# Reordering the first 32 token tiles of a hybrid decoder layer, with new places for the gate weights and for the first recurrence step

## The chip, the cores and the metric

The kernel runs on the 8 cores of one Trainium2 chip. Each core takes one of the 8 sequences of the batch and does the whole layer for it, and the cores share no data. The metric is the device time of the slowest core in microseconds. For each version several executions are timed, and one more execution is profiled; every row of a trace below comes from that profiled execution.

## The reference, cut to what matters

One decoder layer over x of shape (8, 4096, 1024), float32. Attention has 8 heads of 64, key blocks of 256 and the 3 best past blocks for each query; the recurrent branch is 1024 wide, the MLP 4096.

```python
h = rmsnorm(x, norm1_w)
q, k, v, xr, yr, ga, gr = split(h @ w_in)       # 512 512 512 1024 1024 1024 1024
o_attn = moba_attention(rmsnorm(q), rmsnorm(k), v, rel_bias)
xr = causal_depthwise_conv(xr)                  # 4 taps
r, i = sigmoid(block_diag(xr, w_a)), sigmoid(block_diag(xr, w_i))
a = exp(-8 * r * softplus(-lam))
hr = linear_scan(a, sqrt(1 - a*a) * i * xr)     # along the sequence
o_rnn = hr * gelu(yr)
merged = sigmoid(ga) * (o_attn @ w_proj_attn) + sigmoid(gr) * (o_rnn @ w_proj_rnn)
x = x + merged @ w_out
x = x + square(relu(rmsnorm(x, norm2_w) @ w_ff1)) @ w_ff2
```

## The kernel before, in words

**Three stages.** Tokens come in 32 tiles of 128 (index t) and 8 chunks of 512 (index c, four tiles each). The *front* norms every token tile and makes q, k and v. *Stage B* does the recurrent branch and both gates, chunk by chunk. The last stage does attention, the output projection and the MLP, with the attention units spread among the dense ones. Matmuls are bf16, and nearly all have 128 x 512 outputs.

**How the order comes about.** Every instruction goes through the helper at line 533 (DMAs at 538), which names the tiles that it reads and writes. `Prog.deps` derives the waits from these names, and also from addresses: SBUF is handed out by `alloc` as a stack, and the first use of a tile waits for every reader and writer of older tiles on the same bytes. `Prog.schedule` is a planner with a fixed cost for each operation: it runs the program once on paper and at each step lets each engine take the ready instruction that stands earliest in the text. That fixes each engine's order; on the chip every engine and every DMA queue then runs strictly in it. `keep_busy` puts filler matmuls (line 1448, on `onesf`) where the planner sees TensorE idle for long.

**The front.** `load_x` (624) loads a token tile into one of four `xs` tiles, over SP's queue. `load_w` and `cast_w` (632, 637) load the q, k and v weights as float32 into four `stg` tiles of 1 MB, two for each matrix, and cast them to bf16: the first half on VectorE, the second on ScalarE. `FEn(t)` (697) is the norm: ScalarE squares and sums into `stat`, GpSimd adds EPS and raises to the power -0.5 (`rstd`), VectorE scales into `hb`, TensorE transposes eight times, ScalarE copies the bank to `hT` (six tiles), and SP stores it to `h_s` in DRAM. `FEp(t, j)` (736) is q (j = 0) or k (j = 1): eight matmuls through `FEmm` (718) into a bank of `abank` (1 to 4), ScalarE's square into `sq`, VectorE's reduce into `ssq`, GpSimd's add and power on `ssq`, VectorE's scale into `qa` or `ktm`, four transposes into bank 7, and a copy out: q by VectorE, k by ScalarE. `FEv(t)` (727) is v: eight matmuls and one copy by ScalarE into `vc0` (chunk 0) or into the one staging tile `vst`, which is stored after each fourth tile. The order of the text is at lines 889 to 937: norm of tiles 0 to 3, then q, k and v of these four, then for each t from 4 on the norm of tile t + 1 and q, k, v of tile t. From t = 10 the loop also deals out the units of `attention0` (784, chunk 0's attention). At t = 28 to 31 it calls `RNN(0, [t - 28])` (837), the x and y projections and the convolution of four of the eight channel tiles of chunk 0. GpSimd's DMA queue loads the recurrent weights `wB` on even t from 4.

**Into stage B.** `stageB(s, g)` (1032) does half the channel tiles of chunk s: `RNN`, then the attention gate `GA(s, m)` (968) and, for the chunk before, the recurrent gate `GR(s - 1, m)` (988), with `RNN2` (862: gates, scan and `orn`) between them. The gate weights `wga`, `wgr` and `wpr` (eight matmuls' worth per two m) and `wps` (chunk 0's attention projection, two tiles used in turn) come over GpSimd's DMA queue as float32 and are cast on the way. Their tiles lie on bytes that the front used. Offsets from the start of the front's own tiles: `wqkv0` 0, `wqkv1` 8192, `wqkv2` 16384, `xs` 24576, `hb` 40960, `junk` and `nw` 45056, `sq` 51200, `qa` 55296, `hT` 72768. Before the change `wps` and `oTb` lie on `wqkv1`, `wga0` and `wga1` on `wqkv2`, `wga2` and `wga3` on `xs0` and `xs1`, `wgr0` and `wpr0` on `xs2` and `xs3`. `GA` writes its sigmoid's tanh to `t1_0` and `t1_1` in turn and stores each to DRAM (`t1_s`).

**Into the last stage.** `GR(7, m)` (called from `gate1u`, 1384) uses six tiles in turn (`t6`, 963) and stores each to `rm_s`. Of the last stage's tiles `rl1` (1104, the MLP's relu) lies on `t2_0`, and weight slabs `wsl0` and `wsl1` (1099) lie on `wga`.

## Time and profile before

| | us |
|---|---|
| median of the 3 timed runs | 2297.49 |
| lowest of them | 2292.65 |
| the profiled execution, its own time | 2292.41 |
| its span on the slowest core (core 0) | 2290.9 |
| spans of the 8 cores | 2281.9 to 2290.9 |

The span runs from the first to the last instruction of the slowest core, and 1.5 us of the execution lie around it. TensorE is busy for 2247.7 us of the span, ScalarE for 1331.5, VectorE for 1177.0 and GpSimd for 620.7.

In the rows, PE is TensorE, PEld its weight loads, DVE VectorE, ACT ScalarE, POOL GpSimd and SP SyncE. A name like `s_xs` is the tile `xs`, with the buffer number left out. PEclk is the granted clock of TensorE as a share of 2.4 GHz.

### The profile page before, as it was taken

Reading aid. Unit: us, or ns where it says so; the run is one execution under the profiler, and the core shown is the slowest. Engines: PE = TensorE matmul, PEld = TensorE weight load, DVE = VectorE, ACT = ScalarE, POOL = GpSimd, SP = SyncE. Lnnn points to the kernel's source line nnn. Section 1 sums busy time; section 2 is a strip of 40 time slices with the busy share of each in tenths; the row PEclk is TensorE's granted clock in tenths of the full one; section 3 lists DMA queues with packets and bytes.
Section 4 is the critical chain, followed back from the end, with each engine's and each line's share of the span. In section 5 each row is a group of like instructions: output and inputs, shape, how many; then the busy total and the mean of one; then the engine's idle time right before and its main releaser. Section 6 shows DMA issues by size and latency. Waiting matters only on the chain.

```text
span 2290.9 us, 43788 instructions; the slowest of 8 cores (2281.9 to 2290.9 us)
## 1 busy us (share of the span) xinstructions
PE 2247.7 (98%) x14565; PEld 1101.9 (48%) x14565; DVE 1177.0 (51%) x2198; ACT 1331.5 (58%) x2347; POOL 620.7 (27%) x598
## 2 busy tenths in 40 slices
PE   7999989999999999999999999999999999999999
PEld 3455434444444444554555545555555555554444
DVE  5788588787878774554353343324323423233322
ACT  5676567677676755475647647655656475562111
POOL 5777545444434440010011011102001101111200
PEclk9999999999999999999999999999999999999999
DMA  8877724766754365475455565546645544644543
GB/s 258 242 214 188 147 85 113 132 127 137 132 123 100 120 186 180 153 215 180 150 192 160 163 199 165 166 147 203 183 140 183 175 161 157 190 141 150 172 158 128
DMA packets 139626, 372.98 MB, mean 163 GB/s; under 512 B 14565, under 2 KB 48654, under 8 KB 120464
## 3 DMA queue, kind: packets, MB, share of 16 engines
q1 hardware_dynamic: 133072, 338.20, 46.5%
q0 software_dynamic: 6336, 31.98, 10.2%
q8 instruction: 123, 2.02, 0.4%
q14 instruction: 95, 0.78, 0.1%
HBM read 330.54 MB, written 90.71 MB: 184 GB/s over the span
## 4 chain that ended last, share of the span: by engine, by line
PE 89%; DMA 3%; issue 3%; DVE 2%; POOL 2%; ACT 1%; SPq 0%; DVEq 0%; POOLq 0%; ACTq 0%
PE bank L533 89%; POOL s_ssq L533 1%; DMA t_s<-s_t 1%; DMA s_qT<-s_mskT 1%; DMA outT<-s_x1T 1%; DMA s_xs<-x 1%; DMA s_wga<-wr_p 0%; DMA rm_s<-s_t 0%; DVE s_ssq L533 0%; DVE s_xr L533 0%; DVE s_cv L533 0%; POOL s_rstd L533 0%; DVE s_t L533 0%; SPq L538 0%; DVE s_hb L533 0%
## 5 line engine op out<-in xcount | busy, mean ns | idle before, releaser
L533 ACT ACTIVATE s_PT<-bank 128x512 bf16<-128x512 f32 (+1 forms) x1120 | 578.5, 566 | 298.6 <-PE bank L533 212.7
L533 PE MATMUL bank<-s_h2T,s_wsl 128*128 128x512 bf16 x2048 | 526.2, 379 | 0.0
L533 PE MATMUL bank<-s_uT,s_wsl 128*128 128x512 bf16 x2048 | 512.7, 379 | 0.1
L533 PEld LDWEIGHTS bank<-s_Vr,s_PT 128*128 128x128 bf16 x4144 | 267.7, 97 | 253.3 <-issue 10.0
L533 PE MATMUL bank<-s_qT,s_kTr 80*128 80x512 bf16 (+1 forms) x1120 | 362.4, 364 | 2.7 <-DMA s_qT<-s_mskT 2.7
L533 ACT ACTIVATE s_rl<-bank 128x512 f32<-128x512 f32 x256 | 152.8, 597 | 267.0 <-PE bank L533 253.5
L533 PE MATMUL bank<-s_Vr,s_PT 128*128 128x65 bf16 x4144 | 304.4, 193 | 3.6 <-ACT s_PT L533 3.6
L533 PEld LDWEIGHTS bank<-s_h2T,s_wsl 128*128 128x128 bf16 x2048 | 191.3, 98 | 173.7 <-issue 0.8
L533 PEld LDWEIGHTS bank<-s_uT,s_wsl 128*128 128x128 bf16 x2048 | 185.1, 98 | 168.0 <-issue 2.6
L533 DVE TENSOR_TENSOR s_uT<-s_rl 128x512 bf16<-128x512 f32 x176 | 123.2, 700 | 262.5 <-ACT s_rl L533 262.1
L533 DVE TENSOR_TENSOR s_x1T<-bank,s_x1T 128x512 f32<-128x512 f32 x128 | 88.3, 691 | 310.7 <-PE bank L533 310.2
L533 POOL TENSOR_TENSOR s_uT<-s_rl 128x512 bf16<-128x512 f32 x80 | 83.5, 1044 | 604.6 <-ACT s_rl L533 604.6
L533 PE MATMUL bank<-s_wqkv,s_hT 128*128 128x512 bf16 x768 | 188.2, 385 | 1.6 <-ACT s_hT L533 1.2
L533 DVE TENSOR_TENSOR bank<-bank,s_BT 128x256 f32<-128x256 f32 (+1 forms) x312 | 111.7, 377 | 138.8 <-PE bank L533 137.7
L533 DVE SCALAR_TENSOR_TENSOR s_cv<-s_xr,s_pvec,s_cv 128x512 f32<-128x512 f32 x192 | 164.4, 922 | 1.2 <-ACT s_cv L533 0.6
L533 POOL TENSOR_TENSOR s_orn<-s_ii,s_gq 128x512 bf16<-128x512 f32 x64 | 115.6, 1817 | 115.5 <-DVE s_ii L533 115.4
L533 POOL TENSOR_TENSOR s_ss<-s_ss,s_sqt 128x512 f32<-128x512 f32 x48 | 60.9, 1269 | 277.1 <-ACT s_sqt L533 275.0
L533 PE MATMUL bank<-s_mT,s_wo 128*128 128x512 bf16 x512 | 134.0, 379 | 1.4 <-DVE s_x1T L533 1.0
L533 POOL TENSOR_TENSOR s_mT<-s_t1r,s_rmr 128x512 bf16<-128x512 f32 x28 | 36.4, 1299 | 351.1 <-DVE s_t1r L533 297.4
L533 PE MATMUL bank<-s_hTb,s_wx 128*128 128x512 bf16 x512 | 122.9, 384 | 4.1 <-ACT s_t L533 4.1
L533 PEld LDWEIGHTS bank<-s_qT,s_kTr 80*128 80x128 bf16 x1120 | 104.7, 98 | 41.3 <-issue 4.7
L533 PE MATMUL bank<-s_orn,s_wpr 128*128 128x512 bf16 x512 | 122.1, 380 | 1.0 <-POOL s_orn L533 0.9
(145 smaller groups left out, 2825.4 us busy)
## 6 DMA issues: line engine op xcount, KB each, us to landing
s_wsl<-wff_s SPq DMA_DIRECT2D x128, 1024.0 KB, 5.3
s_xs<-x SPq DMA_DIRECT2D x32, 512.0 KB, 6.6
t_s<-s_t SPq DMA_DIRECT2D x64, 256.0 KB, 6.5
wff_s<-wff_p POOLq DMA_DIRECT2D x16, 1024.0 KB, 16.5
s_x1T<-xT SPq DMA_DIRECT2D x64, 256.0 KB, 4.2
outT<-s_x1T SPq DMA_DIRECT2D x64, 256.0 KB, 4.8
s_rmr<-rm_s SPq DMA_DIRECT2D x56, 256.0 KB, 4.6
s_t1r<-t_s SPq DMA_DIRECT2D x56, 256.0 KB, 3.9
```

What stands on the lines that cost most here:

```text
L533: return P.add(eng, lambda e, m=meth, kw=kw: getattr(e, m)(**kw), reads, writes, cost=c_, lat=lat, fam=fam, tag=tag or (writes[0] if write ...
```

## The change

The front's first eight tiles go through in three passes, v first, then q, then k, and no longer four tiles at a time; `load_w` takes the matrices in the order v, q, k, after the first four token tiles; the first half of the casts of q and k moves from VectorE to GpSimd; `hT` copies of tiles 0 to 3 move from ScalarE to VectorE, and q's copies of tiles 0 to 11 from VectorE to ScalarE; two more `hT` tiles (`hTe`) hold eight tiles at once; their stores (`HST`) wait for the cast of q's weights; six banks in place of four serve the three passes. From tile 8 on the norm runs two tiles ahead. The v staging tile is doubled (`vst2`). `RNN(0, ...)` comes at t = 26 to 29 and `RNN2(0, 0)` at t = 31, and the last step of `RNN2` becomes `RNN3`, which runs in stage B. `wga` lies on `xs0` to `xs3`, `wps` (now four tiles) on `junk`, `nw` and `sq0`, `oTb` on `hb`, `wgr0` and `wpr0` on `wqkv2`; `wgr` and `wpr` 1 to 3 are issued after the two halves of stage B's first step. For chunk 0 `GA` writes to the six tiles of `t6` in turn. In the last stage `wsl0` now lies on `wgr0` and `wpr0`, `wsl1` and `wsl2` on `wga`, and `rl1` on `mst`.

```diff
+        vst2 = alloc("vst2", [NH, VW], BF16)
+        hTe = [alloc("hTe%d" % i, [8, 128], BF16) for i in range(2)]
...
+        NE = 8
+        def hslot(t):
+            i = t if t < NE else (t - NE) % NHT
+            return (hT[i], "hT%d" % i) if i < NHT else (hTe[i - NHT], "hTe%d" % (i - NHT))
+        WORD = (2, 0, 1)
...
-                op(("vector", "scalar")[i], ("tensor_copy", "copy")[i], ["stg%d" % g], ["wqkv%d:%d" % (j, i)], out=wqkv[j][:, 4 * i:4 * i + 4, :], in_=stg[g])
+                w_ = WORD[j]
+                op(("gpsimd" if j else "vector", "scalar")[i], ("tensor_copy", "copy")[i], ["stg%d" % g], ["wqkv%d:%d" % (w_, i)], out=wqkv[w_][:, 4 * i:4 * i + 4, :], in_=stg[g])
...
-        load_w(0)
         for t in range(1, NXS):
             load_x(t)
-        load_w(1)
-        cast_w(0)
+        load_w(0)
...
-        abank = ring([1, 2, 3, 4])
+        abank0 = ring([1, 2, 3, 4])
+        ebank = ring([1, 2, 3, 4, 5, 6])
...
+            if t < 4:
+                op("vector", "tensor_copy", ["B%d" % b], [hk], out=h_, in_=bankb[b].rearrange("p (a b) -> p a b", a=8, b=128))
+                return
             op("scalar", "copy", ["B%d" % b], [hk], out=h_, in_=bankb[b].rearrange("p (a b) -> p a b", a=8, b=128))
-            dma("sync", h_s[t], h_, "h%d" % (t % NHT), [hk], ["h_s%d" % t])
+            if t >= NE:
+                HST(t)
+        def HST(t):
+            h_, hk = hslot(t)
+            dma("sync", h_s[t], h_, "st_" + hk, [hk], ["h_s%d" % t], extra=P.after("wqkv0:1") if t < NE else ())
...
-            v_, vk = (vc0, "vc0") if c == 0 else (vst, "vst")
+            v_, vk = (vc0, "vc0") if c == 0 else ((vst2, "vst2"), (vst, "vst"))[c % 2]
...
+        def RNN3(c, g):
+            for ct in range(NR * g, NR * g + NR):
+                r = ct % NR
+                so = (c * 8 + ct) % NORN
                 op("gpsimd", "tensor_tensor", ["ii%d" % r, "gq%d" % r], ["orn%d" % so], out=orn[so], in0=ii[r], in1=gq[r], op=ALU.mult)
         for t in range(4):
             FEn(t)
-        for t in range(4):
+        cast_w(0)
+        for t in range(4, NE):
+            load_x(t)
+        for j in (1, 2):
+            load_w(j)
+        for t in range(NE):
+            FEv(t)
+            if t + 4 < NE:
+                FEn(t + 4)
+        cast_w(1)
+        for t in range(NE):
             FEp(t, 0)
+            HST(t)
+        load_x(NE)
+        cast_w(2)
+        for t in range(NE):
             FEp(t, 1)
+            if t in (1, 5):
+                FEn(NE + t // 5)
...
+        for t in range(NE, NT):
+            if t + 2 < NT:
+                FEn(t + 2)
...
-            if t >= 28:
-                RNN(0, [t - 28], rbank)
+            if 26 <= t < 30:
+                RNN(0, [t - 26], rbank)
+            if t == NT - 1:
+                RNN2(0, 0, rbank)
...
+        gatew(0)
+        for p in range(4):
+            wga.append(alloc("wga%d" % p, [8, 256], BF16))
+        baseD = cur[0]
         oTb = alloc("oTb", [4, CH], BF16)
-        wps = [alloc("wps%d" % i, [4, 256], BF16) for i in range(2)]
+        wps = [alloc("wps%d" % i, [4, 256], BF16) for i in range(4)]
...
-            op("scalar", "activation", ["B%d" % b, "hbias"], ["t1_%d" % s], out=t1[s], in_=bankf[b], func=AF.Tanh, scale=0.5, bias=hbias[:, m, 2:3])
+            ta, tk = (t1[s], "t1_%d" % s) if c > 0 else t6[m % 6]
+            op("scalar", "activation", ["B%d" % b, "hbias"], [tk], out=ta, in_=bankf[b], func=AF.Tanh, scale=0.5, bias=hbias[:, m, 2:3])
...
+        WGR(0)
...
+                    if s + g > 0:
+                        RNN2(s, g, dbank)
+                    RNN3(s, g)
+            if s == 0:
+                for p in ((1,), (2, 3))[g]:
+                    WGR(p)
...
-        wsl = [alloc("wsl%d" % i, [4096], BF16) for i in range(2)]
+        wsl2 = alloc("wsl2", [4096], BF16)
+        wsl = [alloc("wsl%d" % i, [4096], BF16) for i in range(2)] + [wsl2]
...
-        rl.append(alloc("rl1", [CH], F32))
         t1r = [alloc("t1r%d" % i, [CH], F32) for i in range(2)]
         rmr = [alloc("rmr%d" % i, [CH], F32) for i in range(2)]
+        rl.append(alloc("rl1", [CH], F32))
```

## Rows read from the trace of the kernel before

**Rows 1.** The page's 40 equal slices of the span: TensorE busy and granted clock.

```profile
PE   7999989999999999999999999999999999999999
PEclk9999999999999999999999999999999999999999
```

**Rows 2.** Windows: stretch, length, busy PE PEld DVE ACT POOL, PEclk, DMA share, GB/s.

```profile
0.00:17.00 17.00, 13.35 (x50) 5.21 (x50) 7.87 (x19) 5.42 (x7) 4.97 (x8) 1.00 0.81 250
17.00:60.00 43.00, 34.95 (x187) 16.16 (x188) 27.05 (x38) 26.60 (x41) 27.71 (x35) 0.88 0.84 263
...
80.00:255.00 175.00, 169.33 (x1149) 88.91 (x1148) 139.75 (x252) 116.17 (x201) 125.49 (x152) 1.00 0.77 199
255.00:300.00 45.00, 37.56 (x163) 15.98 (x162) 28.16 (x42) 26.22 (x40) 23.82 (x26) 0.92 0.87 166
300.00:340.00 40.00, 38.75 (x179) 17.25 (x178) 29.68 (x44) 27.53 (x42) 16.11 (x13) 1.00 0.19 67
340.00:820.00 480.00, 476.96 (x2197) 214.81 (x2195) 378.62 (x521) 337.48 (x512) 217.05 (x184) 1.00 0.58 126
820.00:900.00 80.00, 75.61 (x403) 34.52 (x402) 43.12 (x72) 41.86 (x67) 21.01 (x16) 0.98 0.63 183
```

**Rows 3.** The same view for the filler matmuls alone (PE, PEld).

```profile
17.00:60.00 43.00, 4.75 (x19) 1.78 (x19) 0.88 0.84 263
...
255.00:300.00 45.00, 2.73 (x8) 0.93 (x8) 0.92 0.87 166
```

**Rows 4.** The chain that ended last, in order of time: start, length, what.

```profile
259.87 10.38 DMA s_wga<-wr_p
...
274.04 16.14 DMA t_s<-s_t
```

**Rows 5.** The same chain between 860 and 900 us.

```profile
879.59 9.63 DMA rm_s<-s_t
```

**Rows 6.** Timeline of TensorE from 26 to 70 us: start, length, what, idle time before.

```profile
29.26 0.38 PE L533 MATMUL bank<-s_identb,s_qa 128*128 128x128 bf16 x4 [2.27 <-DVE s_qa L533]
29.48 5.74 PE L533 MATMUL bank<-s_wqkv,s_hT 128*128 128x512 bf16 x18
...
51.97 0.59 PE L533 MATMUL bank<-s_identb,s_ktm 128*128 128x128 bf16 x4 [3.53 <-DVE s_ktm L533]
```

**Rows 7.** Windows of the q, k and v matmuls and weight casts (PE PEld DVE ACT).

```profile
17.00:60.00 43.00, 27.53 (x100) 10.38 (x101) 2.45 (x2) 3.80 (x2) 0.88 0.84 263
60.00:80.00 20.00, 17.84 (x78) 7.01 (x75) 0.00 (x0) 0.00 (x0) 1.00 0.76 221
80.00:84.00 4.00, 3.60 (x17) 1.48 (x16) 0.00 (x0) 0.00 (x0) 1.00 1.00 189
```

**Rows 8.** DMA queues in the first 30 us: packets, MB, share of 16 engines.

```profile
q1 hardware_dynamic: 1825, 8.58, 89.7%
```

**Rows 9.** Timeline of ScalarE from 0 to 23 us.

```profile
14.22 1.90 ACT L533 CAST s_wqkv<-s_stg 128x2048 bf16<-128x2048 f32 x1 [8.51 <-DMA s_stg<-wqkv_p]
```

**Rows 10.** Groups by form, 0 to 300 us: busy us, mean ns, idle before.

```profile
L533 POOL TENSOR_TENSOR s_ssq<-s_ssq,s_mhalf 128x8 f32<-128x8 f32 x64 | 109.9, 1717 | 7.9
...
L533 POOL TENSOR_SCALAR s_ssq<-s_ssq 128x8 f32<-128x8 f32 x64 | 22.6, 353 | 35.8 <-DVE s_ssq L533 31.2 <-DVE s_xr L533 1.1 <-DVE s_kmBD L533 0.6
...
L533 ACT ACTIVATE s_kstr<-bank,s_qkw 128x512 bf16<-128x512 bf16 x28 | 19.3, 688 | 6.6 <-PE bank L533 6.2
...
L533 POOL TENSOR_TENSOR s_rstd<-s_stat,s_mhalf 128x1 f32<-128x1 f32 x32 | 19.1, 598 | 3.8
```

**Rows 11.** Casts on GpSimd, whole span: ns min/median/max.

```profile
L533 POOL CAST s_cvb<-s_cv x64: 606/1000/1074, 236.8 to 816.7; 128x512 bf16<-128x512 f32 x64
```

**Rows 12.** The v staging tile: idle time before its instructions; landing of its stores.

```profile
  PE bank L533: 13.8, 15
...
DMA to landing us min/median/max: 4.0/4.4/9.4
```

**Rows 13.** Timeline of TensorE from 868 to 900 us.

```profile
890.43 0.33 PE L533 MATMUL bank<-s_Vr,s_PT 128*128 128x65 bf16 x3 [2.38 <-ACT s_PT L533]
```

More of the change, by code:

```diff
@@ L656, in build_nc @@
             op("vector", "memset", [], ["qc0:z"], ap=qc0.rearrange("p (a e) n -> p a e n", e=2)[(1 - h2) * 64:(2 - h2) * 64, :, h2, :], constant=0.0)
-        for v_, vk in ((vc0, "vc0"), (vst, "vst")):
+        for v_, vk in ((vc0, "vc0"), (vst, "vst"), (vst2, "vst2")):
             op("gpsimd", "memset", [], [vk], ap=v_.rearrange("p a b -> p (a b)"), constant=1.0)
@@ L739, in FEp @@
             s = t % 2
-            sk = "ssq%d" % (2 * s + j)
-            ss_ = ssq[2 * s + j]
-            dst, dk = ((qa[s], "qa%d" % s), (ktm[s], "ktm%d" % s))[j]
+            i_, v_, u_ = (t % 4, t % 2, t // 2 % 2) if t < NE else (2 * s + j, j, j)
+            sk = "ssq%d" % i_
+            ss_ = ssq[i_]
+            dst, dk = ((qa[s], "qa%d" % s), (ktm[s], "ktm%d" % s))[u_]
             b = FEmm(t, j)
-            op("scalar", "activation", ["B%d" % b], ["sq%d" % j], out=sq[j], in_=bankf[b], func=AF.Square, scale=DH ** -0.5)
-            op("vector", "tensor_reduce", ["sq%d" % j], [sk], out=ss_, in_=sq[j].rearrange("p (a b) -> p a b", a=8, b=64), axis=AX.X, op=ALU.add)
+            op("scalar", "activation", ["B%d" % b], ["sq%d" % v_], out=sq[v_], in_=bankf[b], func=AF.Square, scale=DH ** -0.5)
+            op("vector", "tensor_reduce", ["sq%d" % v_], [sk], out=ss_, in_=sq[v_].rearrange("p (a b) -> p a b", a=8, b=64), axis=AX.X, op=ALU.add)
             op("gpsimd", "tensor_scalar", [sk], [sk], out=ss_, in0=ss_, scalar1=EPS, scalar2=None, op0=ALU.add)
@@ L768, in FEp @@
             if j == 0:
-                op("vector", "tensor_copy", ["B%d" % b], [qk_], out=q_[:, :, o_:o_ + 128], in_=src)
+                op(*(("scalar", "copy") if t < NE + 4 else ("vector", "tensor_copy")), ["B%d" % b], [qk_], out=q_[:, :, o_:o_ + 128], in_=src)
                 if t % 2 == 1 and c > 0:
@@ L890, in build_nc @@
             FEn(t)
-        for t in range(4):
+        cast_w(0)
[9 more added lines that the diff above has]
+        for t in range(NE):
             FEp(t, 0)
-        cast_w(1)
-        FEn(4)
-        load_w(2)
-        for t in range(4):
+            HST(t)
+        load_x(NE)
+        cast_w(2)
+        for t in range(NE):
             FEp(t, 1)
-        cast_w(2)
-        for t in range(4):
-            FEv(t)
-        for t in range(4, NT):
-            if t + 1 < NT:
-                FEn(t + 1)
+            if t in (1, 5):
+                FEn(NE + t // 5)
+            if t == 3:
+                bias_table(P.after("hTe1"))
+            if t == 5:
+                bias_table1()
+        for t in range(NE, NT):
+            if t in (11, 13):
+                kmeans.pop()()
+            if t + 2 < NT:
+                FEn(t + 2)
             FEp(t, 0)
@@ L927, in build_nc @@
                 at0 = attention0()
-            if t >= 10:
-                for _ in range(2 if t < 24 else 4):
+            if t >= 12:
+                for _ in range(2 if t < 18 else 3):
                     if at0:
@@ L947, in build_nc, with gatew @@
         baseC = cur[0]
+        hTb[2] = alloc("hTb2", [TPC, 8, 128], BF16)
+        wgr = [None] * 4
+        wpr = [None] * 4
+        def gatew(p):
+            wgr[p] = alloc("wgr%d" % p, [8, 256], BF16)
+            wpr[p] = alloc("wpr%d" % p, [8, 256], BF16)
+        gatew(0)
+        for p in range(4):
+            wga.append(alloc("wga%d" % p, [8, 256], BF16))
+        baseD = cur[0]
         st.append(contextlib.ExitStack())
         oTb = alloc("oTb", [4, CH], BF16)
-        wps = [alloc("wps%d" % i, [4, 256], BF16) for i in range(2)]
+        wps = [alloc("wps%d" % i, [4, 256], BF16) for i in range(4)]
+        endD = cur[0]
         st.pop().close()
-        cur[0] = baseC
-        hTb[2] = alloc("hTb2", [TPC, 8, 128], BF16)
-        for p in range(4):
-            wga.append(alloc("wga%d" % p, [8, 256], BF16))
-        for p in range(4):
-            for l_, nm in ((wgr, "wgr"), (wpr, "wpr")):
-                l_.append(alloc("%s%d" % (nm, p), [8, 256], BF16))
-        orn += [alloc("orn%d" % i, [CH], BF16) for i in range(8, NORN)]
+        cur[0] = baseD
+        gatew(3)
+        orn += [alloc("orn%d" % i, [CH], BF16) for i in range(8, 12)]
+        assert endD <= cur[0]
+        gatew(1)
+        gatew(2)
+        orn += [alloc("orn%d" % i, [CH], BF16) for i in range(12, NORN)]
         t1 = [alloc("t1_%d" % i, [CH], F32) for i in range(2)]
```

52 lines of the change are left out of this document (23 added, 29 removed).

## The prediction

> **What bounds the kernel now.** The page's slices come first: TensorE is busy nine tenths or more in all slices of 57 us but the first (7) and the sixth (8), and the granted clock has a 9 everywhere [rows 1]; the reader sees there that the early part has most to give. The windows say how much. From 340 to 820 us 2197 matmuls take 476.96 us, 0.217 us each, with 3 us idle [rows 2]: this stretch is bound by TensorE, and the change takes no matmul away. What TensorE loses in the other stretches is idle time, plus fillers, plus half of each microsecond that it spends at 1.2 GHz (a mean clock of 0.88 means 0.24 of the stretch at half speed, so 0.12 of it is lost).
>
> From 17 to 60 us: 43 - 34.95 = 8.1 idle, 19 fillers at 0.217 = 4.1, clock 0.12 x 43 = 5.2; together 17.4 us of 43 [rows 2, 3]. From 255 to 300: 7.4 idle, 8 fillers 1.7, clock 0.08 x 45 = 3.6; together 12.7, and 1.3 more up to 340. From 80 to 255: 5.7 idle in 175. From 820 to 900: 4.4 idle. So the places are the start, the step from the front into stage B, and the step into the last stage.
>
> **The change, part by part.**
>
> *Start, three passes.* A token tile needs 24 matmuls of 512 columns for q, k, v (5.2 us) and 16 transposes; a transpose has a quarter of the columns, so I take 0.054 us each, 0.87 together. Eight tiles: 8 x 6.07 = 48.6 us. Before, the eighth tile's 192nd matmul is done near 84 us: 100 + 78 + 17 are counted by then, with a few counted twice at the edges [rows 7]. Why so late: ScalarE waits in its order for the second weight half until 14.22, casts for 1.9 us, and the first `hT` copy stands behind it [rows 9]; afterwards TensorE waits tile by tile for the q and k chain (2.27 and 3.53 us), and behind such a wait 18 matmuls take 5.74 us instead of 3.9 [rows 6].
>
> After, SP's queue carries the same 6.3 MB first, only with the four token tiles ahead of the v and q weights. At 8.58 MB in 30 us [rows 8] the first 4.2 MB take 14.7 us; I add 3 us, because the first bytes land late (the first 2.6 MB were there at 14.2, not at 9.2 [rows 9]): v's weights are there at 18, cast by 20. v needs no power on GpSimd, so its matmuls can run densely; q's weights follow at about 25, tiles 4 to 7 at 25 to 33, k's weights at 40, always before the backlog of TensorE is used up. From 20 us TensorE has some 47 us of work left: done at 67 if nothing else binds.
>
> GpSimd binds more. Sixteen q and k chains at 1.717 + 0.353 = 2.07 us are 33.1; norms of tiles 4 to 9 at 0.598 + 0.353 are 5.7 [rows 10]; two weight casts come new. No row has this cast; the nearest is 128 x 512 at 0.606 to 1.074 [rows 11], times four 2.4 to 4.3 us. I take 3. The sum is 44.8, of which some 6 lies before the first q chain is ready at 31 (weights 25, cast 3, matmuls and square 3). So 31 + 39 = 70, and 2 for the last scale and transposes: 72. Gain 84 - 72 = **12 us**. Upper end 84 - 67 = 17. Lower end: were TensorE to stay as unproductive as from 17 to 60 now ((43 - 17.4)/43 = 0.6), the 48.6 us would take 81 and the passes end at 101, a loss of 17. I take 12, since the cause of those waits (one tile's chain after another, four banks) is what six banks and four scale tiles take away.
>
> The rows show casts of one shape on GpSimd between 0.606 and 1.074 us [rows 11]. The Trainium skill (GPSIMD Engine Reference, Key points) says that GpSimd shares its SBUF interfaces with VectorE and contends with VectorE instructions that read two SBUF inputs; `hb`'s scaling is one of these. By that rule the casts go to the upper end, 4.3, and the passes end at 74.6 in place of 72 and the sum below comes to 2269.6. The trace agrees that two speeds exist, not with what runs beside them.
>
> *Other moves at the start.* q's copies go to ScalarE, two per tile; the nearest row is 0.688 for a whole 128-partition copy [rows 10], so 1.4 us per tile at most, against VectorE's relief; hidden as long as ScalarE stays under TensorE's 1.95 us per pass (q's square beside it is smaller than 0.688, sum 2.1): worth 0, at worst 8 x 0.15 = 1.2. The GpSimd fill of `vst2` lies before 18 us, where TensorE has no data: 0. The stores `HST` wait for the cast of q's weights at about 28; behind them on SP stand the loads of tiles 8 and on, wanted 40 us later: 0.
>
> *Front from tile 8.* v's staging tile: ScalarE's 13.8 us of idle time before its copies ended on TensorE alone, and a store lands in 4.4 [rows 12], so a second tile is worth 0. Norm two tiles ahead: 0 to 4 of the 5.7 us idle. The recurrence two tiles sooner adds no work but puts ScalarE's and VectorE's share beside q and k; -4 to 0. Together **0**, from -4 to +4.
>
> *Step into stage B.* Now the chain has 10.38 us for the load of `wga` and 16.14 us for a store of `t1` that lands late among the weight loads [rows 4]. Both go. `wga` on `xs` can load once tiles 28 to 31 are normed, at t = 26 to 29; from t = 26 on TensorE has 6 x 6.07 us of q, k, v and 64 x 0.217 of the first projections left, 50 us in all, against four loads at the 10.38 us seen, 42 us, of which the first one is wanted first. `GA(0, 0)` to `GA(0, 5)` each have a tile of their own and wait for no store. On GpSimd's queue the loads wait for `xs`, `junk`, `nw` and `sq`; behind them stand the last tiles' powers, so if ScalarE is late by some microseconds GpSimd is too, and the banks with it: up to 3. `wgr` and `wpr` later: wanted in stage B's second step, over 50 us on; a late one would cost one load, 10.4; I take 0. What is late next is the chain of `RNN2(0, 0)` itself (tanh, exp, sqrt, scan, `orn`), which TensorE covers with eight `GA` units of 12 matmuls, 20.8 us. I leave 3.5 of the 12.7 + 1.3 lost now, gain **10.5 us**. Ends: 0 (a new wait takes it all) and 14.
>
> *Step into the last stage.* `rl1` waits 9.63 us for a store from `t2_0` [rows 5]; ScalarE holds the exponentials back behind it, and TensorE idles 2.38 us and restarts slower [rows 13]. `rl1` on `mst`, long unused, does not wait. `wsl0` now waits for `GR(7, 1)`, over 15 us before its first use: 0. Gain **3 us**; ends 0 and 4.4, all that is idle there.
>
> *Sum.* 12 + 0 + 10.5 + 3 = 25.5. From the profiled execution's 2292.4: **2267 us**. The median of the runs shown is 2297.5, 0.2% higher, so a median of after may stand as much above this.
>
> **Rivals.** *A, the passes gain little.* GpSimd's power is on the critical path now, and 44.8 us of it pile up; if contention makes each chain 2.6 us, 16 x 0.53 = 8.5 us more. For it: GpSimd's rows. Against it: the v pass needs none. Gain 3 in place of 12: 2276. *B, the wait into stage B is replaced* by the scan chain or by GpSimd's blocked queue: gain 3 in place of 10.5: 2274. *C, everything clears*: 17 + 4 + 14 + 4.4 = 39: 2253. Against it: all ends at once. *D, slower.* TensorE works at 1.2 GHz through the passes. Rows: the clock was 0.88 from 17 to 60, and after an idle 2.27 us 18 matmuls took 5.74 us [rows 2, 6]. New idle places are at hand, after the fillers (weights late) and between v and q. At half speed 48.6 us take 97, the passes end at 117 and lose 33; with +13.5 from the other steps the total is +19.5: 2312. It decides from 2 x 25.5 = 51 us at half speed on. Against it: only a quarter of 43 us was slow. The Trainium skill states such a rule (TensorE: Matmul & The Clock Gate, What's actually happening): the throttled state is the default and activity lifts it; the trace agrees in that the low clock follows idle time. *E, it doesn't do what it says*: the planner takes what is ready, so k's and q's passes may mix and `wga` go out late: no gain, 2292.
>
> **How the numbers follow.** Forecast 0.51 (own range 2257 to 2277), A 0.18, B 0.13, C 0.11, D 0.04, E 0.03. The range reaches over A and B and most of C to near E: 2250 to 2290. About 2% (46 us) is what a measurement can tell from no change; only the lower part of C is beyond it on one side, and on the other only a D longer than I priced: faster 0.06, same 0.92, slower 0.02.
>
> **What would show it.** Right: first qkv matmuls near 16 to 20 us, the 192nd near 72, idle under 6 us from 20 to 70 with the clock near 1; no `wga` load and no `t1` store in the chain, `wga` issued before the last q tile; under 5 us lost from the last v matmul on; no `rm_s` piece near 880; from there on the same rows as before, shifted. Wrong: the clock under 0.9 in the passes (D), GpSimd over 90% busy with TensorE waiting for `qa` and `ktm` (A), TensorE waiting for `orn` or `cv` between the front and stage B (B). The forecast fails as a whole if the stretch from 340 us on changes its length.

## The result: half of the forecast gain, and the profile after

| | before | after |
|---|---|---|
| median, us | 2296.04 (2291.42 to 2532.52) | 2284.32 (2279.34 to 2387.57) |
| ratio | | 0.9942, 95% interval 0.9924 to 0.9959 |
| slowest core's span in the profiled execution | 2290.9 | 2277.8 (core 4) |
| spans of the 8 cores | 2281.9 to 2290.9 | 2270.9 to 2277.8 |

The highest times are executions in which the cores of one die ran at a lower granted clock, and the ratio compares the others. It is 13.3 us of the profiled execution's 2292.4, where 25.5 were forecast; its interval lies below 1, so the kernel is faster, by less than 1%. 2279 by the ratio lies in the range (2250 to 2290) and above the forecast's own (2257 to 2277).

The page of the kernel after, 40 slices, answers to [rows 1]: the first slice has 8 in place of 7, the sixth's 8 is gone, and the third (114 to 171 us) has one that it had not.

```profile
PE   8989999999999999999999999999999999999999
PEclk9999999999999999999999999999999999999999
```

Windows of the slowest core after, with the columns of [rows 2].

```profile
17.00:60.00 43.00, 39.32 (x224) 19.09 (x224) 20.16 (x25) 31.66 (x49) 24.28 (x28) 0.96 1.03 317
...
80.00:255.00 175.00, 165.65 (x1099) 86.42 (x1098) 138.03 (x251) 115.20 (x199) 122.20 (x152) 0.98 0.77 186
255.00:300.00 45.00, 40.69 (x190) 18.16 (x188) 31.16 (x50) 29.09 (x45) 23.23 (x25) 0.92 0.75 165
300.00:340.00 40.00, 38.32 (x178) 17.07 (x176) 30.30 (x42) 31.25 (x48) 19.21 (x16) 1.00 0.30 80
340.00:820.00 480.00, 476.59 (x2201) 215.08 (x2199) 376.29 (x516) 337.52 (x512) 215.16 (x183) 1.00 0.53 126
820.00:900.00 80.00, 77.98 (x459) 36.73 (x457) 45.88 (x83) 43.30 (x76) 19.19 (x15) 1.00 0.63 186
```

Against [rows 2] (the slowest core of each): from 17 to 60 us the idle time is 3.7 us in place of 8.1 and the clock 0.96 in place of 0.88; that is the passes. From 80 to 255 it grew, 9.4 idle in place of 5.7, and the clock fell to 0.98. From 255 to 300 it is 4.3 in place of 7.4, but the clock is still 0.92: something new idles there. From 820 to 900: 2.0 in place of 4.4. From 340 to 820 nothing changed, as forecast.

So the passes did gain time, and the front behind them loses more than it did. The same view for the q, k and v matmuls and weight casts of core 4 after, as in [rows 7]: 193 are counted by 75 us, so the eighth tile's last matmul is done near 75, where it was 84.

```profile
17.00:60.00 43.00, 33.78 (x144) 14.04 (x144) 1.22 (x1) 5.70 (x3) 3.78 (x2) 0.96 1.03 317
60.00:75.00 15.00, 11.85 (x49) 4.43 (x48) 0.00 (x0) 0.00 (x0) 0.00 (x0) 1.00 0.94 231
```

Two new waits stand out. The first is ScalarE's, near 165 us. Its timeline on core 4 after, and then TensorE's (start, length, what, idle time before and its releaser):

```profile
163.18 0.62 ACT L533 ACTIVATE s_sq<-bank 128x512 f32<-128x512 f32 x1
168.86 1.06 ACT L533 ACTIVATE s_junk<-s_xs 128x1024 bf16<-128x1024 f32 x1 [5.05 <-DMA s_xs<-x]
...
169.91 0.47 ACT L533 ACTIVATE s_PTa<-bank 128x384 bf16<-128x384 f32 x1
```

```profile
170.53 0.32 PE L533 MATMUL bank<-s_vc,s_PTa 128*128 128x65 bf16 x3 [4.21 <-ACT s_PTa L533]
...
170.86 3.19 PE L533 MATMUL bank<-s_wqkv,s_hT 128*128 128x512 bf16 x7
```

The norm's square (`junk`) of a token tile stands in ScalarE's fixed order ahead of an exponential of `attention0`, and its load has not landed. TensorE idles 4.21 us for the exponential, and then 7 matmuls take 3.19 us, 0.456 each, twice the 0.217 of [rows 2]: the lower clock level. The load itself, in the chain of waits of core 4 after:

```profile
158.57 10.15 DMA s_xs<-x
```

The planner reckons 1.6 us for the bytes and 2 on top. Cores 1, 3, 4 and 6 have this stall in this execution, the others don't; all eight run the same order.

The second is GpSimd's, in the step into stage B. Its timeline on core 4 after:

```profile
269.46 1.04 POOL L533 TENSOR_TENSOR s_rr<-s_aa 128x512 f32<-128x512 f32 x1 [0.47 <-DVE s_aa L533]
283.40 0.57 POOL L538 DMA_DIRECT2D s_wgr<-wr_p  x1 [12.90 <-DMA q_s<-s_qstr]
283.97 0.54 POOL L538 DMA_DIRECT2D s_wpr<-wpr_p  x1
284.51 2.50 POOL L533 TENSOR_TENSOR s_orn<-s_ii,s_gq 128x512 bf16<-128x512 f32 x2
```

The load of a `wgr` tile overwrites the staging of q and waits 12.90 us for the last store from it. The multiplies into `orn` stand behind it, ScalarE's next `gq` waits for them (9.35 us), and TensorE for that. ScalarE's timeline there, and then TensorE's:

```profile
285.94 0.60 ACT L533 ACTIVATE s_gq<-bank 128x512 f32<-128x512 f32 x1 [9.35 <-POOL s_orn L533]
```

```profile
286.79 1.86 PE L533 MATMUL bank<-s_oTb,s_wps 128*128 128x512 bf16 x4 [4.31 <-ACT s_gq L533]
```

The stores were issued between 258 and 270 us among five weight loads of GpSimd's queue; the DMA view of that stretch (KB each, us to landing):

```profile
v_s<-s_vst SPq DMA_DIRECT2D x1, 576.0 KB, 21.4
...
q_s<-s_qstr SPq DMA_DIRECT2D x1, 256.0 KB, 19.2
```

The v staging store took 4.4 us by its median in [rows 12], and 9.4 at most.

### The profile page after: what moved, and what is told of

Read it like the earlier page. It is cut to its first block, busy times and chain, and to the rows that moved or that the text cites. A ratio compares the mean times of both kernels' runs of the same rounds, so it can differ in the third digit from the quotient of the medians.

```text
span 2277.8 us, 43808 instructions; the slowest of 8 cores (2270.9 to 2277.8 us)
## 1 busy us (share of the span) xinstructions
PE 2240.9 (98%) x14559; PEld 1100.7 (48%) x14559; DVE 1170.6 (51%) x2184; ACT 1336.3 (59%) x2359; POOL 622.5 (27%) x601
## 4 chain that ended last, share of the span: by engine, by line
PE 89%; issue 3%; DMA 3%; POOL 2%; DVE 2%; ACT 1%; SPq 0%; DVEq 0%; POOLq 0%; ACTq 0%
PE bank L533 89%; POOL s_ssq L533 2%; DMA s_xs<-x 1%; DMA s_qkcol<-qk_col 1%; DVE s_cv L533 0%; DMA s_x1T<-xT 0%; DMA outT<-s_x1T 0%; DMA s_qT<-s_mskT 0%; SPq L538 0%; DVE s_ii L533 0%; DVE s_x1T L533 0%; DVE s_xr L533 0%; DVE s_t L533 0%; ACT L533 0%; DVE s_ssq L533 0%
## 5 line engine op out<-in xcount | busy, mean ns | idle before, releaser
L533 PE MATMUL bank<-s_wqkv,s_hT 128*128 128x512 bf16 x720 | 176.1, 384 | 1.4 <-DVE s_qa L533 1.2
L533 PE MATMUL bank<-s_hTb,s_wga 128*128 128x512 bf16 x512 | 122.8, 380 | 0.0
```

The costliest lines, as they stand in the source:

```text
L533: return P.add(eng, lambda e, m=meth, kw=kw: getattr(e, m)(**kw), reads, writes, cost=c_, lat=lat, fam=fam, tag=tag or (writes[0] if write ...
```

## The experiments

**The measure.** Times of this kernel move by several microseconds with the core that happens to be slowest, so each stage is also judged by what TensorE loses in it: the stretch's length less what the matmuls that start in it need at 2.4 GHz (0.216 us for 512 columns, 0.056 for 128; fillers count as lost). The table has the mean over the six cores of each profiled execution whose matmul records are complete, the end of the 192nd q, k, v matmul (eighth tile) and of the last one, the median of the eight spans, and the ratio of times to the kernel before, each measured beside it on the same chip. e9 is the kernel after once more: between the two a stage differs by up to 1.0 us before 260 us and by 1.6 from 260 to 300.

| kernel | 0 to 75 | 75 to 140 | 140 to 260 | 260 to 300 | 300 to end | 8th tile | last | median span | ratio (95%) |
|---|---|---|---|---|---|---|---|---|---|
| before | 29.8 | 3.8 | 6.6 | 13.1 | 25.0 | 82.7 | 257.8 | 2287.7 | |
| after | 21.8 | 6.8 | 5.5 | 6.4 | 24.1 | 73.8 | 255.8 | 2273.9 | 0.9942 (0.9924 to 0.9959) |
| e1 | 22.2 | 6.8 | 6.5 | 1.2 | 26.6 | 74.2 | 257.2 | 2270.2 | 0.9933 (0.9897 to 0.9970) |
| e2 | 22.1 | 11.2 | 4.1 | 6.3 | 24.1 | 73.5 | 259.0 | 2277.1 | 0.9923 (0.9894 to 0.9952) |
| e3 | 20.1 | 7.2 | 6.1 | 7.2 | 26.5 | 71.3 | 255.2 | 2277.8 | 0.9947 (0.9909 to 0.9984) |
| e4 | 20.5 | 8.1 | 5.9 | 0.9 | 27.9 | 71.8 | 256.2 | 2273.8 | 0.9916 (0.9884 to 0.9948) |
| e5 | 19.9 | 10.2 | 7.4 | 6.0 | 22.3 | 72.0 | 259.5 | 2275.3 | 0.9944 (0.9927 to 0.9960) |
| e6 | 27.8 | 4.7 | 3.0 | 7.2 | 27.2 | 81.4 | 258.2 | 2278.2 | 0.9938 (0.9919 to 0.9956) |
| e7 | 22.6 | 6.7 | 6.2 | 5.3 | 25.1 | 74.7 | 257.2 | 2274.6 | |
| e8 | 22.6 | 9.8 | 8.1 | 3.4 | 38.2 | 74.6 | 262.5 | 2291.6 | 0.9989 (0.9974 to 1.0003) |
| e9 | 22.8 | 6.7 | 4.5 | 8.0 | 23.4 | 74.8 | 255.8 | 2274.2 | 0.9941 (0.9929 to 0.9954) |
| e10 | 21.8 | 8.2 | 2.0 | 1.6 | 24.6 | 72.0 | 253.7 | 2268.4 | 0.9896 (0.9878 to 0.9914) |
| e11 | 28.3 | 4.7 | 3.1 | 3.8 | 24.7 | 81.9 | 258.7 | 2273.5 | 0.9928 (0.9915 to 0.9942) |
| e12 | 31.6 | 0.3 | 4.1 | 1.8 | 28.8 | 84.5 | 257.7 | 2276.1 | 0.9926 (0.9913 to 0.9940) |
| e13 | 19.7 | 4.2 | 5.5 | 2.7 | 27.4 | 71.8 | 251.2 | 2268.3 | 0.9885 (0.9863 to 0.9907) |
| e14 | 23.2 | 3.1 | 5.7 | 1.5 | 24.6 | 76.6 | 253.8 | 2266.9 | 0.9897 (0.9873 to 0.9921) |

From before to after the first five columns give 8.0 - 3.0 + 1.1 + 6.7 + 0.9 = 13.7 us, the medians of the spans 13.8: the table accounts for the change. All edits below are made to the kernel after.

**e1, the gate loads behind the multiplies.**

```diff
         def WGR(p):
+            late = P.after("orn3") if p else ()
-            dma("gpsimd", wgr[p], ..., [], ["wgr%d" % p])
+            dma("gpsimd", wgr[p], ..., [], ["wgr%d" % p], extra=late)
```

> The loads of wgr and wpr 1 to 3 stand behind the multiplies orn0 to orn3 in GpSimd's order, nothing else is changed. Theory (GpSimd's queue is blocked by the load of wgr2, which waits 12.90 us for the last q stores, and the orn multiplies stand behind it): the wait of ScalarE's next gq for GpSimd (9.3 us at 285.9 in the changed kernel) goes, TensorE's idle 4.31 us at 286.8 and the low clock after it go, the stretch 260 to 300 us has about 2 us idle in place of 4.3 and a clock of 0.96 or more in place of 0.91; the execution becomes 4 to 6 us shorter than the changed kernel's, about 2279. Rival 1 (the scan chain itself is late next): TensorE still idles 3 us or more near 285, now behind the scan on VectorE; 0 to 1 us gained. Rival 2 (the gate weights then come too late): TensorE waits for wgr or wpr near 300 us, up to 10 us lost, no gain.

The loss from 260 to 300 us is 1.1 to 1.3 us on the six cores, in place of 3.7 to 7.8: 5.2 less by the mean, as the theory said. The window of core 4 in e1, to hold against 255 to 300 above:

```profile
255.00:300.00 45.00, 44.62 (x215) 20.15 (x214) 32.42 (x52) 36.78 (x56) 26.38 (x28) 1.00 0.70 146
```

GpSimd's timeline in e1: the multiplies now wait for the scan (`ii`) alone, start 11 and 7 us earlier, and the load follows them. The rival of the scan chain falls, since TensorE covers that wait.

```profile
273.43 3.78 POOL L533 TENSOR_TENSOR s_orn<-s_ii,s_gq 128x512 bf16<-128x512 f32 x2 [4.17 <-DVE s_ii L533]
280.30 3.33 POOL L533 TENSOR_TENSOR s_orn<-s_ii,s_gq 128x512 bf16<-128x512 f32 x2 [3.09 <-DVE s_ii L533]
284.18 0.59 POOL L538 DMA_DIRECT2D s_wgr<-wr_p  x1 [0.55 <-POOL s_orn L533]
```

The time itself can't show it: the interval is wide, and core 5 lost 24 us behind 900 us where the other five lost 9 to 16. Its waits of TensorE from 900 us on in e1:

```profile
PE bank L533 <- DMA s_qT<-s_mskT: 8.6, 4, 3.0
```

That load of the mask, in the last stage, is late on other cores in other executions (core 4 of the kernel after loses 0.8 us for it, core 4 of e9 3.7). It belongs to no part of the change, and here it decides which core is slowest.

**e2, the norm one tile ahead, and e3, the square later in the order.**

```diff
-            if t in (1, 5):
-                FEn(NE + t // 5)
+            if t == 1:
+                FEn(NE)
...
-            if t + 2 < NT:
-                FEn(t + 2)
+            if t + 1 < NT:
+                FEn(t + 1)
```

> The norm runs one tile ahead from tile 9 on, as in the kernel before, in place of two; the loads of the token tiles move with it. Theory (ScalarE's squaring of tile 28 stands too early in its fixed order because of the norm two ahead, and the attention's exponentials stand behind it): the stall of TensorE at 160 to 170 us (4.21 us idle, then half clock; 5 to 7 us on four of the eight cores) goes, 140 to 180 us has 1.5 us idle or less on every core in place of 4.9 on the slowest, and the execution becomes 4 to 6 us shorter on the slow cores, some 2279. Rival 1 (the collision of the x load with a load on GpSimd's queue would have been there anyway): the same stall, at another tile. Rival 2 (the second tile ahead hides something else): the stall goes, but TensorE idles more from 84 to 140 us, waiting for hb, 3 us or more.

```diff
         def load_x(t, extra=()):
-            dma("sync", xs[t % NXS], ..., extra=extra)
+            dma("sync", xs[t % NXS], ..., extra=extra, lat=6000.0 if t > NE else 0.0)
...
-                fin = pipe[e] + 2000.0
+                fin = pipe[e] + 2000.0 + o.lat
```

> The norm stays two tiles ahead; the planner only reckons 6 us more until a token tile's load from tile 9 on has landed, so the squaring stands later in ScalarE's order and the load keeps its place on SP. Theory (the place of the squaring in ScalarE's order is what costs): the wait of ScalarE for x (5.05 us at 163.8 on core 4) falls under 1.5 us on every core, the stall of TensorE at 160 to 170 us goes, 4 to 6 us on the slow cores. Rival 1 (the transfer itself is late for hb, whatever the order): TensorE waits for hb's transposes instead, 3 us or more in the same place. Rival 2 (another instruction of the attention is the late one): the stall stays.

Both take the stall at 165 us away, and neither gains time. In e2 the losses from 75 to 140 us rise from 6.8 to 11.2, in the place and by the size of rival 2 but not waiting for `hb`. TensorE waits for the load of `hk`, and then for a `kstr` that stands behind a square waiting for its token tile, which is rival 1's stall at another tile. TensorE's timeline on core 7 of e2, and then ScalarE's:

```profile
98.89 0.59 PE L533 MATMUL bank<-s_hk,s_Js 128*128 128x512 bf16 x1 [3.41 <-DMA s_hk<-scr_w]
...
122.80 0.58 PE L533 MATMUL bank<-s_identb,s_qa 128*128 128x128 bf16 x4 [3.60 <-ACT s_kstr L533]
```

```profile
120.93 1.06 ACT L533 ACTIVATE s_junk<-s_xs 128x1024 bf16<-128x1024 f32 x1 [4.63 <-DMA s_xs<-x]
```

In e3 ScalarE's wait for `x` falls to 1.5 us at most, as forecast. The loss from 140 to 260 becomes alike on all cores, 5.8 to 6.4 in place of 2.7 to 8.8, and its mean does not fall (6.1 in place of 5.5). On core 1, without the late load, TensorE waits 2.2 us there for `qa`, which waits for GpSimd's power.

**e4, e1 and e3 together.**

> The edits of the two kernels with the gate loads behind the orn multiplies and with the squaring placed later, together. If the two stalls are independent and each costs what the trace shows on the slow cores, 4.3 idle and 3 of the clock in one place, 4 idle and some clock in the other: 8 to 12 us shorter than the changed kernel, 2272 to 2276. If one gives back the other (the same late front is only moved): no more than the better of the two alone.

0.9 us lost from 260 to 300, 5.9 from 140 to 260: the wait at the step into stage B is worth its price, the stall at 165 us is replaced. The forecast of two independent gains fails.

**e5, GpSimd relieved.**

```diff
-            op("gpsimd", "tensor_scalar", [sk], [sk], out=ss_, in0=ss_, scalar1=EPS, ...)
+            op("vector", "tensor_scalar", [sk], [sk], out=ss_, in0=ss_, scalar1=EPS, ...)
```

> The addition of EPS to the sums of squares of q and k moves from GpSimd to VectorE for all tiles (64 instructions of 0.27 us leave GpSimd, 4.3 us of them in the passes). Theory (GpSimd's add and power bound the passes and the tiles behind them: GpSimd is 92% busy from 60 to 100 us, and TensorE loses some 9 us from 60 to 140 against 4 to 5 before): the 192nd q, k, v matmul is done near 71 us in place of 74 to 75, TensorE's loss from 60 to 140 us falls by 3 us or more, 3 to 4 us gained by 140 us. Rival 1 (VectorE, 81 to 87% busy there, is as near its limit): nothing is gained by 140 us, TensorE waits for VectorE's qa and ktm as now. Rival 2 (the tiles' order on ScalarE binds): no change within 1 us.

The theory holds for the passes and no farther. The chain of waits of core 4 after, from 58 to 80 us, runs over the power:

```profile
by line: POOL s_ssq L533 66.8%; issue 29.2%; POOL s_stat L533 2.3%; POOLq L341 1.0%; POOL s_rstd L533 0.9%; POOL s_wx L538 0.4%
```

From 60 to 75 us TensorE of core 4 is busy 14.88 us in e5, where it was 13.60, and the eighth tile is done at 72.0 on the mean. But 75 to 140 loses 10.2. The chain of core 4 in e5 there:

```profile
85.94 11.20 DMA s_xs<-x
```

A token tile takes 11.20 us, ScalarE waits in its order, and TensorE idles 4.15 us at 99 us. Relieving GpSimd alone uncovers the late tile; placing the square later alone (e3) uncovers GpSimd.

**e6, the old start in the changed kernel.**

```diff
-        NE = 8
+        NE = 4
-        WORD = (2, 0, 1)
+        WORD = (0, 1, 2)
...
+        for t in range(4):
+            FEp(t, 0)
+        cast_w(1)
+        FEn(4)
+        load_w(2)
+        for t in range(4):
+            FEp(t, 1)
+        cast_w(2)
+        for t in range(4):
+            FEv(t)
+        FEn(5)
         for t in range(NE, NT):
```

> The start goes back to what it was before the change (four tiles at a time, q then k then v, loads, casts and copies as before, four banks); all else stays as changed: norm two ahead, two v tiles, sooner recurrence, places of the gate weights, relu tile. Theory (the passes gain 9 to 10 us by the eighth tile and some 4 of it are given back up to 140 us by a GpSimd that has fallen behind): the eighth tile is done near 84 us, but the last q, k, v matmul comes only 4 to 6 us later than in the changed kernel, and the time is 4 to 6 us longer, 2288 to 2290. Rival 1 (the passes are worth the 12 us forecast, and the front behind them loses 6 or more for its own reasons, the norm two ahead or the recurrence): 10 us or more longer, 2294. Rival 2 (the start is worth nothing at 260 us, since the front is bound elsewhere): within 2 us.

This is the run that settles the largest term. The eighth tile is done at 81.4, 7.6 us later than after, but the last q, k, v matmul only 2.4 later, and the time is the same (0.9938 against 0.9942). Up to 260 us the losses are 35.5 against 34.1, and with the changed kernel's own front they are 34.0 in e9 and 35.5 in e1 and e7: the passes are worth some 1.4 us, no more than executions of one front differ by, rival 2. Of the 6.1 us that the changed kernel gained by 260, 4.7 are there without them, so they come from the rest of the front, 2.0 of them before 75 us. Windows of core 4 in e6:

```profile
75.00:140.00 65.00, 61.38 (x396) 31.07 (x395) 50.00 (x82) 41.96 (x69) 53.11 (x62) 1.00 1.03 238
140.00:260.00 120.00, 118.71 (x802) 62.28 (x800) 94.87 (x182) 83.47 (x149) 85.31 (x103) 1.00 0.72 164
```

**e7, the relu tile back.**

```diff
+        rl.append(alloc("rl1", [CH], F32))
         t1r = [alloc("t1r%d" % i, [CH], F32) for i in range(2)]
         rmr = [alloc("rmr%d" % i, [CH], F32) for i in range(2)]
-        rl.append(alloc("rl1", [CH], F32))
```

> The relu tile rl1 goes back to its place ahead of t1r and rmr; the order of t6 and all else stay as changed. Theory (the change of place and the new order of t6 took away a wait for a store of about 3 us): a wait of ScalarE for a store of rm_s near 870 us, as in the kernel before, TensorE idles 2 to 2.5 us there, 820 to 900 us loses 8 us in place of 5. Rival (the wait was hidden on most cores, or the new order of t6 alone takes it away): 820 to 900 us loses 5 us as now, 0 to 1 us longer.

`rl1` lies on `t2_0` again, and the wait doesn't return: the slowest wait of ScalarE for a relu bank from 860 to 895 us (core 1 of e7) is for TensorE.

```profile
ACT s_rl L533 <- PE bank L533: 1.7, 3, 1.2
```

820 to 900 loses 4.7 us by the mean, as in the kernel after (6.7 before). The change also turns the order of `t6` round: `t2_0`, which had `GR(7, 0)` and `GR(7, 6)`, now has `GR(7, 2)` alone and is stored early. That is enough by itself; the move of `rl1` is worth nothing beside it. No ratio came of its timed runs.

**e8, the planner told that all DMAs are slow.**

```diff
-                fin = pipe[e] + 2000.0
+                fin = pipe[e] + 6000.0
```

> The gate loads stand behind the orn multiplies, and the planner reckons 4 us more for every DMA to land (6 in place of 2 us on top of its transfer); nothing else. Theory (what is left of the losses between 84 and 300 us comes of instructions that stand in a fixed order in front of others and wait for DMAs which land later than planned): ScalarE's 5.05 us for the token tile of tile 28, the 2.7 and 2.5 us of other cores and the loss from 140 to 180 us go, 4 us or more gained on the slow cores beside the gate loads alone, near 2274. Rival (the planner, with pessimistic loads, puts the work itself later, so that TensorE idles for it): 84 to 300 us loses as much as with the gate loads alone, with other names in it.

The rival holds, and more: 75 to 260 us loses 17.9 in place of 13.3 (e1), and 300 to the end 12 us more. The planner, seeing TensorE idle on paper, put fillers into the last stage: 78 stand behind 900 us, where the kernel after has none. The groups of the filler matmuls in the whole span, core 4 after and core 7 of e8:

```profile
L1505 PE MATMUL bank<-s_onesf 128*128 128x512 bf16 x77 | 20.9, 412 | 1.5 <-DVE s_mhalf L533 1.5
```

```profile
L1506 PE MATMUL bank<-s_onesf 128*128 128x512 bf16 x159 | 40.4, 397 | 1.5 <-DVE s_mhalf L533 1.5
```

78 at 0.216 are 16.8 us, more than the loss rose.

**e9 to e12, what adds up.** e9 is the changed kernel itself; e10 is e1, e3 and e5 together; e11 is e6 with e1; e12 is e11 with e5.

> The changed kernel as it is, beside the three that follow, so that their times stand against it on one chip: 0.994 of the kernel before. By the place of the two waits it should again show 4 to 8 us lost from 260 to 300 us on every core, and the stall near 165 us on some of the cores only.

> Three edits of earlier kernels together: gate loads behind the orn multiplies, the planner's landing of the token tiles 6 us later, EPS of q and k added by VectorE. Theory (the start's gain was given back by two things at once, a GpSimd fallen behind and ScalarE waiting in its order for token tiles; alone each edit uncovers the other): the eighth tile is done near 70 us, 75 to 260 us loses 8 us or less on every core in place of 10 to 17, 260 to 300 loses 1 us, and the profiled cores' median span is near 2264, 10 us under the changed kernel's. Rival (the front behind the passes is bound by VectorE or ScalarE as a whole): the eighth tile is done near 70, but 75 to 260 us still loses 12 us or more, and the last q, k, v matmul stays near 258 us.

> The start of the kernel before with the rest of the change, and the gate loads behind the orn multiplies. Theory (the three passes are worth 0 to 2 us in the end, the gate loads' place 6 on every core): 260 to 300 us loses 1 us in place of 7.4, all else as in the run with the old start; 4 to 7 us shorter than that and than the changed kernel. Rival (the old start reaches the step into stage B in another state, another wait is late): 260 to 300 us keeps 4 us or more.

> As the one before, with EPS of q and k added by VectorE. Theory (with four tiles at a time GpSimd does not fall behind, so its load does not bind there): the loss from 60 to 140 us stays within 2 us, same time within 2 us. Rival (GpSimd's power bounds the front at any start): 3 us or more gained by 140 us.

e9 repeats the result; the stall at 165 us is on core 0 now (8.0 us lost from 140 to 180) and hardly on others. e10 is 0.45% faster than e9 on the same chip, and the intervals don't meet. 140 to 260 us loses 2.0, which neither e3 (6.1) nor e5 (7.4) alone came near; the eighth tile comes at 72, not 70, and 75 to 140 still loses 8.2; two late loads are part of it. On core 0 TensorE waits 3.5 us for `hk`, which lands 17.2 us after its issue; on core 2 it waits 1.9 us for `hk` and 3.3 us behind VectorE's `hbias`, which waits for the load of `pvec`. e11: with the old start the gate loads gain 3.4 of 7.2 us there, less than forecast. e12 has the same time as e11, as forecast, but not for the reason forecast: 75 to 140 us loses 4.4 less than in e11, and the start 3.3 more. On core 5 two waits make up the second: ScalarE's square for its token tile, behind which TensorE idles 1.64 us, and VectorE's `hbias` for the load of `pvec`. The addition of EPS, which this edit gave to VectorE, stands behind `hbias`, so that power, `ktm` and TensorE come late. ScalarE's timeline, VectorE's, TensorE's, the chain of waits and the window from 60 to 75 us:

```profile
61.73 1.06 ACT L533 ACTIVATE s_junk<-s_xs 128x1024 bf16<-128x1024 f32 x1 [3.49 <-DMA s_xs<-x]
```

```profile
63.11 0.18 DVE L533 TENSOR_SCALAR s_hbias<-s_pvec 128x8 f32<-128x8 f32 x1 [3.00 <-DMA s_pvec<-pvec]
63.22 0.17 DVE L533 TENSOR_SCALAR s_ssq<-s_ssq 128x8 f32<-128x8 f32 x1
```

```profile
66.16 0.58 PE L533 MATMUL bank<-s_identb,s_ktm 128*128 128x128 bf16 x4 [2.28 <-DVE s_ktm L533]
```

```profile
48.11 14.91 DMA s_pvec<-pvec
```

```profile
60.00:75.00 15.00, 11.07 (x56) 5.13 (x55) 6.80 (x18) 5.77 (x12) 6.31 (x6) 0.77 1.04 296
```

**e13 and e14, four edits with the passes and without.** Both have the edits of e10 and one more:

```diff
-            if t == 9:
+            if t == 12:
                 for g in range(4):
                     bias_table2(g)
```

> The three edits of the best kernel so far (gate loads behind the orn multiplies, token tiles' landing 6 us later for the planner, EPS by VectorE) and a fourth: the bias table's four matmuls stand at tile 12 in place of 9, since TensorE there waited up to 3.5 us for the load of hk (17 us from issue to landing). Theory: the wait for hk goes, 75 to 140 us loses 4 to 6 us in place of 6.5 to 9.4, the last q, k, v matmul comes near 250 us, 2 to 4 us shorter than 2273. Rival (another wait comes in its place, since VectorE and ScalarE are over 80% busy there): 75 to 140 us loses 7 us or more, same time within 1 us.

> The same four edits with the old start. Theory (the passes gain 9 us by the eighth tile, and with the four waits out the front keeps them): 8 us or more longer than the kernel with the passes and the four edits, the last q, k, v matmul 8 us later than there. Rival 1 (the front behind the start runs at a rate of its own, set by a transfer or an engine, and an early start only waits for it): within 3 us, the last q, k, v matmul within 3 us. In between: some 4 to 5, part of each.

Their ratios are 0.9885 and 0.9897, inside each other's intervals; up to 300 us they lose 32.1 and 33.5 us. The old start without the passes now has its eighth tile at 76.6, 5 to 8 us sooner than in e6, e11 and e12, and the last q, k, v matmul 2.6 us behind e13's. The same window of core 5 in e14:

```profile
60.00:75.00 15.00, 14.95 (x99) 7.65 (x97) 11.97 (x26) 11.06 (x20) 11.45 (x13) 1.00 0.98 213
```

So what the old start lost was for the most part not its form: with a later landing time for the planner, and with GpSimd relieved, it keeps up. Here too the passes are worth some 1.4 us, no more than the kernel after differs from itself up to 300 us (40.5, and 42.0 in e9). The front of e13 is not free of waits: from 140 to 260 us it loses 5.5, where e10, without the fourth edit, loses 2.0. e10, e13 and e14 all beat both kernels, the changed one by 10 to 13 us as the ratios go (e10 beside e9 on one chip, e13 and e14 on another chip); which of the three is best stays open, and so does what the later square alone would do with the old start.

## Why the prediction was wrong, point by point

**The step that failed is the sum, and in it the start's term.** Each term was priced where it occurs, and then added as if a microsecond won at 72 us were kept to the end. The start's "12" measured 9 by the eighth tile (82.7 to 73.8; forecast 84 to 72), 5.0 by 140 us (33.6 to 28.6) and some 1.4, which is within the spread, when only the start is exchanged (e6 against after, e14 against e13). Of the 25.5 us, the start and the front were to give 12 by 260 us and gave 6.1, the step into stage B 10.5 and gave 6.7, the last stage 3 and gave 0.9 from 300 us on.

The term also sets two different ends against each other: 84 is the 192nd matmul before, 72 the end of what follows GpSimd's sixteenth power after. That power ended at 87.2 us before and at 83.8 after, by the mean of the six cores, where 70 was forecast: 3.4 us won. The 192nd matmul ran ahead of it, with 12 of the 16 powers done on each of these cores (14 before), so that it came near 72 is luck. On core 4 the first chain reaches GpSimd at 37.1 us (forecast: 31), and from there to 84.7 the sixteen take 47.6 us, not 39. A wait of 4.25 us for VectorE's sums is part of that; the rest was not taken apart. GpSimd's timeline (the sixteenth power is the first of the two in the last row):

```profile
39.14 1.89 POOL L533 CAST s_wqkv<-s_stg 128x2048 bf16<-128x2048 f32 x1
45.27 0.25 POOL L533 TENSOR_SCALAR s_ssq<-s_ssq 128x8 f32<-128x8 f32 x1 [4.25 <-DVE s_ssq L533]
...
83.05 3.28 POOL L533 TENSOR_TENSOR s_ssq<-s_ssq,s_mhalf 128x8 f32<-128x8 f32 x2
```

The first q, k, v matmul came at 22.9 us by the mean (17.8 before; forecast 16 to 20). VectorE, which now copies the first `hT` and casts half of v's weights, has the small `qkw` ahead of the last of these in its order, and waits for the load of `qkcol`, 14.05 us under way on core 4; in the kernel before, VectorE does not wait there. VectorE's timeline on core 4 after:

```profile
19.55 0.16 DVE L533 SCALAR_TENSOR_TENSOR s_qkw<-s_qkcol 128x1 f32<-128x1 f32 x1 [2.03 <-DMA s_qkcol<-qk_col]
```

**"Front from tile 8: 0".** The two changes overlap. With the old start the front from 75 to 260 us loses 7.7 us where it was 10.4; behind the passes it loses 12.3. It was priced from GpSimd's 2.07 us for a chain in the passes alone, though the same engine has two chains, a norm and the issue of weight loads for each later tile and stays 92% busy from 60 to 100 us; and from the token tiles' loads as they landed before. Of the passes it was right that GpSimd is the nearest limit: with the addition of EPS taken off it (e5) the sixteenth power ends at 78.1 in place of 83.8 and the eighth tile at 72.0 in place of 73.8. Rival A, that the passes gain little, came true in the end, in part by the pile of GpSimd's power that it named.

**"Step into stage B: 10.5".** It gained 6.7, and 11.9 with e1: the forecast was right about everything that it took away (no load of `wga` and no store of `t1` is in the chain) and wrong in two sentences. "`wgr` and `wpr` later: I take 0" asked when these weights are wanted, not what stands behind their issue. "GpSimd's blocked queue ... up to 3" had the mechanism and half the size: it reckoned with ScalarE a little late, and the queue waited 12.90 us for a q store that took 19.2. The place was named (rival B) and its cause was a different queue entry.

**"Step into the last stage: 3".** 2.0 by the mean, 4.0 from the slowest core before to the slowest after; the cause was put on the move of `rl1`, and e7 shows that the order of `t6` does it. The slabs are named the wrong way round in the section on the change: by the diff `wsl2` lies on `wgr0` and `wpr0`, and `wsl0` and `wsl1` stay on `wga`.

**Other moves.** The two casts on GpSimd, priced at 3 us each from a bracket of 2.4 to 4.3, took less than its lower end. Their group on core 4 after:

```profile
L533 POOL CAST s_wqkv<-s_stg 128x2048 bf16<-128x2048 f32 x2 | 3.8, 1890 | 6.8 <-DMA s_stg<-wqkv_p 6.8
```

Neither ran beside `hb`'s scaling, so they say nothing of contention. GpSimd's power does: on core 4 after, six of its 64 in the front take 2.03 to 2.76 us, where the median is 1.67, and each of the six runs beside `hb`'s scaling, which reads two tiles in SBUF; of the 39 without it, none takes over 1.86. The first of the six, and VectorE's scaling beside it:

```profile
48.86 2.44 POOL L533 TENSOR_TENSOR s_ssq<-s_ssq,s_mhalf 128x8 f32<-128x8 f32 x1
```

```profile
48.49 1.28 DVE L533 SCALAR_TENSOR_TENSOR s_hb<-s_xs,s_rstd,s_nw 128x1024 bf16<-128x1024 f32 x1
```

The Trainium skill (GPSIMD Engine Reference, Specifications) has GpSimd contend for its SBUF interfaces with VectorE instructions in a two-port mode or with two SBUF inputs; the trace agrees at these powers. Whether a second v tile is worth its forecast 0 was not tried by itself, nor the sooner recurrence. What of e6's 4.7 us is the norm two ahead stays open too; behind the passes, e2 loses 15.3 us from 75 to 260 with the norm one ahead, the kernel after 12.3. The kernel after also deals out the units of `attention0` from tile 12 on, no longer from 10, and at other rates; the prediction did not price this, and no run takes it back.

**Rivals D and E** are out: the clock is 0.96 in the passes, q's and k's passes do not mix, and `wga` is issued between 199 and 217 us, ahead of the last q, k, v matmul.

## What to carry to other kernels

In a kernel whose engines each run a fixed order, a gain in one stage is kept only if the next stage can go faster too: before adding terms, ask of the stage behind which engine or load sets its rate, and price the early start by that. A DMA's issue that may have to wait belongs behind the arithmetic that others wait for, on whichever engine issues it; and the landing time in a planner's model is worth measuring in the stage where the load runs, tile by tile, since a pessimistic figure for all loads (e8) cost more than the optimistic one for a few. Loads that are wanted only once count too: `qkcol`, `pvec` and `hk` landed 14 to 17 us after their issue, and each held up an engine that had their reader early in its order.
